# Weight tiles 89 to 168 in loads of four tiles into four adjacent slots, in place of loads of two

## The edit

Tiles 65 to 88 stay in pairs. Tiles 89 to 168 come in 20 loads of 4 MB from an input `fours` (32 KB to a partition), each into four adjacent slots. Four groups of four slots take turns; a load waits for the use of all four tiles that held its slots, and TensorE waits for the whole load before the first of its tiles. Slots 14, 15, 16 and 17 are not in these groups; tiles 169 to 171 go into 16, 17 and 14, tile 172 into the first slot of a group. The order of the tiles in the stream and the arithmetic are the same.

```diff
 def weight_tiles(n):
-    return sum(t[0] != "rows" for t in STREAM[:min(n, PAIRED.start)]) + max(n - PAIRED.stop, 0)
+    return sum(t[0] != "rows" for t in STREAM[:min(n, PAIRED.start)]) + max(n - FOURS.stop, 0)
...
-PAIRED = range(65, TILES - 4)
+PAIRED, FOURS = range(65, 89), range(89, TILES - 4)
...
-RAW_SLOT += [16, 17] + [COUPLES[(len(PAIRED) // 2 + n) % len(COUPLES)][0] for n in range(2)]
-FULL_AT = [n - 1 if n in PAIRED and (n - PAIRED.start) % 2 else n for n in range(TILES)]
+
+GROUPS_OF_4 = [(0, 1, 2, 3), (6, 7, 8, 9), (10, 11, 12, 13), (18, 19, 4, 5)]
+GROUPS_OF_4.sort(key=lambda c: max(FOURS.start - 1 - RAW_SLOT[::-1].index(k) for k in c))
+for n in range(len(FOURS) // 4):
+    RAW_SLOT.extend(GROUPS_OF_4[n % 4])
+RAW_SLOT += [16, 17, 14] + [GROUPS_OF_4[len(FOURS) // 4 % 4][0]]
+FULL_AT = [n - (n - PAIRED.start) % 2 if n in PAIRED else n - (n - FOURS.start) % 4 if n in FOURS else n for n in range(TILES)]
...
+    four = {c[0]: at(f"four{c[0]}", [P, 4 * TILE], f32, raw_at[c[0]]) for c in GROUPS_OF_4}
...
-            if n in PAIRED:
+            if n in PAIRED or n in FOURS:
                 first += TILE * (n - FULL_AT[n])
-                return couple[RAW_SLOT[FULL_AT[n]]][:, first:first + columns]
+                return (couple if n in PAIRED else four)[RAW_SLOT[FULL_AT[n]]][:, first:first + columns]
...
             for n in range(41, TILES):
-                if n not in PAIRED:
+                if n not in PAIRED and n not in FOURS:
                     load(n)
                 elif n == FULL_AT[n]:
-                    for m in (n, n + 1):
+                    for m in range(n, n + (2 if n in PAIRED else 4)):
                         wait_tile(sp, RAW_BEFORE[m])
-                    sp.dma_start(couple[RAW_SLOT[n]][:, :], couples[(n - PAIRED.start) // 2]) \
-                        .then_inc(raw_full[RAW_SLOT[n]], 16)
+                    dest, src = (couple, couples[(n - PAIRED.start) // 2]) if n in PAIRED else \
+                        (four, fours[(n - FOURS.start) // 4])
+                    sp.dma_start(dest[RAW_SLOT[n]][:, :], src).then_inc(raw_full[RAW_SLOT[n]], 16)
```

More of the change, by code:

```diff
@@ L122, with emit @@
 RAW_USE = [RAW_SLOT[:n + 1].count(RAW_SLOT[n]) for n in range(TILES)]
-def emit(nc, xT, x_near, x_rows, x_own, weights, couples, small, blocks, c_raw_in, norm_final, out):
+def emit(nc, xT, x_near, x_rows, x_own, weights, couples, fours, small, blocks, c_raw_in, norm_final, out):
     f32, f32r, i32 = mybir.dt.float32, mybir.dt.float32r, mybir.dt.int32
@@ L1711, in given @@
         return nc.dram_tensor(name, shape, f32, kind="ExternalInput").ap()
-    args = [given("xT", (4, P, 4, SEQ)), given("x_near", (VT, D_MODEL)), given("x_rows", (4, P, D_MODEL)), given("x_own", (P, 2, NW)), given("weights", (weight_tiles(TILES), P, TILE)), given("couples", (len(PAIRED) // 2, P, 2 * TILE)), given("small", (P, C_SMALL)),
+    args = [given("xT", (4, P, 4, SEQ)), given("x_near", (VT, D_MODEL)), given("x_rows", (4, P, D_MODEL)), given("x_own", (P, 2, NW)), given("weights", (weight_tiles(TILES), P, TILE)), given("couples", (len(PAIRED) // 2, P, 2 * TILE)), given("fours", (len(FOURS) // 4, P, 4 * TILE)), given("small", (P, C_SMALL)),
             given("blocks", (P, C_BLOCKS)), given("c_in", (P, 2, PAIRS, GCH)), given("norm_final", (2, 2 * NW)),
@@ L1749, in lay_out_weights @@
     couples = tiles[first:first + len(PAIRED)].reshape(-1, 2, P, TILE).transpose(0, 2, 1, 3).reshape(-1, P, 2 * TILE)
-    return np.concatenate([tiles[:first], tiles[first + len(PAIRED):]]), np.ascontiguousarray(couples)
+    last = first + len(PAIRED)
+    fours = tiles[last:last + len(FOURS)].reshape(-1, 4, P, TILE).transpose(0, 2, 1, 3).reshape(-1, P, 4 * TILE)
+    return np.concatenate([tiles[:first], tiles[last + len(FOURS):]]), np.ascontiguousarray(couples), \
+        np.ascontiguousarray(fours)
 def pooling_matrices(core):
@@ L1770 @@
      pool_scale, w_out, norm_ffn, w_gate, w_up, w_down) = [a[0] for a in given]
-    weights, couples = lay_out_weights(w_in, w_glu, w_pool, w_out, w_gate, w_up, w_down)
+    weights, couples, fours = lay_out_weights(w_in, w_glu, w_pool, w_out, w_gate, w_up, w_down)
     def by_row(v):
@@ L1807 @@
         x_own = np.ascontiguousarray(by_half(x[OWN * core:OWN * (core + 1)]).reshape(P, 2, NW))
-        in_maps.append({"xT": xT, "x_near": near, "x_rows": np.ascontiguousarray(seen.reshape(4, P, D_MODEL)), "x_own": x_own, "weights": weights, "couples": couples, "small": small, "blocks": blocks, "c_in": c_in,
+        in_maps.append({"xT": xT, "x_near": near, "x_rows": np.ascontiguousarray(seen.reshape(4, P, D_MODEL)), "x_own": x_own, "weights": weights, "couples": couples, "fours": fours, "small": small, "blocks": blocks, "c_in": c_in,
                         "norm_final": by_half(np.asarray(norm_final)).reshape(2, 2 * NW)})
```

## What the kernel has to compute

```python
h = rms_norm(h_res, norm_mix)
proj = h @ w_in                                   # 2048 x 2048
u, v = proj[..., :1024], proj[..., 1024:]
y_ssm = s5_mixer(u, ...)                          # scan over positions, then g * sigmoid(g @ w_glu + b_glu)
y_pool = pool_mixer(v, w_pool, b_pool, pool_scale)
h_res = h_res + concatenate([y_ssm, y_pool]) @ w_out
h = rms_norm(h_res, norm_ffn)
ff = silu(h @ w_gate) * (h @ w_up)                # 2048 x 5632, twice
h_res = h_res + ff @ w_down                       # 5632 x 2048
out = rms_norm(h_res, norm_final)
```

## Where the time went without the edit

| | |
|---|---|
| time, median of 3 runs | 621.89 us (620.42 to 622.12) |
| the profiled execution's own time | 624.99 us |
| its span, slowest core (all cores) | 623.4 us (616.8 to 623.4) |
| PE busy | 503.9 us, 81% |
| chain that ended last: PE, DMA, DVE | 38%, 35%, 14% |
| of it DMA couple<-couples | 32% |
| couple<-couples | 52 issues, 2048 KB each, 51.0 us from issue to landing |
| raw<-weights | 65 issues, 1024 KB each, 13.1 us |
| mean DMA rate | 306 GB/s |

### One profiled run, no edit

One profiled execution on the slowest core, in us unless ns is written; L12 is line 12 of the kernel. 1 busy time (PEld: TensorE's weight loads), 2 busy tenths in 40 slices (PEclk: granted clock), 3 DMA queues, 4 the chain that ended last, 5 costly groups with the idle time before them and its releaser, 6 DMA issues.

```text
span 623.4 us, 8591 instructions; the slowest of 8 cores (616.8 to 623.4 us)
## 1 busy us (share of the span) xinstructions
PE 503.9 (81%) x3298; PEld 300.0 (48%) x3298; DVE 191.5 (31%) x515; ACT 92.0 (15%) x154; POOL 3.9 (1%) x8
## 2 busy tenths in 40 slices
PE   5999999998877399998758667677887868785884
PEld 2776776776534144655344443524444343443521
DVE  4787895999898712000000000000000000000001
ACT  3640575111301022000000000000000000000011
POOL 0010000000000000000000000000000000000000
PEclk9799999999898579999897888977777777878877
DMA  8988994159799999999999999999999999999991
GB/s 230 332 262 292 329 325 151 68 166 340 250 323 328 353 336 300 326 340 345 340 337 343 336 340 339 339 342 340 342 345 337 345 335 336 340 342 334 347 329 61
DMA packets 19159, 190.82 MB, mean 306 GB/s; under 512 B 2144, under 2 KB 2144, under 8 KB 2912
## 3 DMA queue, kind: packets, MB, share of 16 engines
q1 hardware_dynamic: 19120, 190.28, 90.7%
HBM read 189.74 MB, written 0.52 MB: 305 GB/s over the span
## 4 chain that ended last, share of the span: by engine, by line
PE 38%; DMA 35%; DVE 14%; issue 7%; another core or an unknown queue 3%; ACT 2%; DVEq 0%; SPq 0%; ACTq 0%
DMA couple<-couples 32%; PE ps L1476 28%; DMA raw<-weights 2%; DMA xs<-xT 2%; PE ps L1499 1%; PE ps L1534 1%; DVE lam_tmp L859 1%; PE ps L1645 1%; DVE hT L859 1%; PE ps L1647 1%; PE ps L1646 1%; DVE lam L1090 1%; DVE ZT L859 1%; DVE lam L859 1%
## 5 line engine op out<-in xcount | busy, mean ns | idle before, releaser
L1476 PE MATMUL ps<-couple,H 128*64 128x256 f32 x1088 | 154.8, 448 | 56.0 <-DMA couple<-couples 55.9
L1476 PEld LDWEIGHTS ps<-couple,H 128*64 128x64 f32 x1088 | 103.9, 161 | 110.3 <-issue 76.6
L1367 DVE SCALAR_TENSOR_TENSOR fr<-ps,fin,sl 128x256 f32<-128x256 f32 x11 | 5.3, 484 | 342.5 <-PE ps L1476 342.5
L1476 PE MATMUL ps<-couple,F 128*64 128x512 f32 x288 | 85.0, 744 | 20.1 <-DMA couple<-couples 20.1
L1476 PEld LDWEIGHTS ps<-couple,F 128*64 128x64 f32 x288 | 26.7, 166 | 67.3 <-issue 67.2
L1645 PE MATMUL ps<-w_hi,H_hi 128*128 128x512 f32 x128 | 54.5, 426 | 3.2 <-DVE w_lo L890 2.7
L1647 PE MATMUL ps<-w_hi,H_lo 128*128 128x512 f32 x128 | 50.8, 397 | 0.0
L1646 PE MATMUL ps<-w_lo,H_hi 128*128 128x512 f32 x128 | 50.8, 397 | 0.0
L1476 PE MATMUL ps<-raw,H 128*64 128x256 f32 x320 | 35.1, 380 | 0.0
L1645 PEld LDWEIGHTS ps<-w_hi,H_hi 128*128 128x128 f32 x128 | 24.6, 192 | 13.9 <-issue 8.9
L722 ACT COPY F<-ps 128x256 f32<-128x256 f32 x11 | 4.1, 372 | 183.7 <-PE ps L1484 183.7
(11 more groups left out here) (166 smaller groups left out, 401.2 us busy)
## 6 DMA issues: line engine op xcount, KB each, us to landing
couple<-couples SPq DMA_DIRECT2D x52, 2048.0 KB, 51.0
raw<-weights SPq DMA_DIRECT2D x65, 1024.0 KB, 13.1
xs<-xT SPq DMA_DIRECT2D x4, 1024.0 KB, 14.4
raw<-x_rows SPq DMA_DIRECT2D x4, 1024.0 KB, 12.7
bb<-blocks SPq DMA_DIRECT2D x1, 1536.0 KB, 12.9
near<-x_near SPq DMA_DIRECT2D x1, 640.0 KB, 6.7
c_in<-c_in SPq DMA_DIRECT2D x1, 512.0 KB, 16.9
res_row<-x_own SPq DMA_DIRECT2D x1, 512.0 KB, 8.2
```

Of the source, the lines that this page charges most:

```text
L1367: nc.vector.scalar_tensor_tensor(out=fr[r % 2][:, :], in0=ps[:, 4 + r % 2, 0:NW // 2], scalar=fin2[:, 4:5], in1=sl[r % 2][:, :], op0=mult, ...
L1476: ins = mm(ps[OWN * h:OWN * h + OWN, bank, at_:at_ + n], stationary, moving[:, n * h:n * h + n], start=first, stop=last)
```

## Forecast, written ahead of the run

The prediction took the DMA stream to bound the kernel from about 300 us on. A tail 4.0 to 5.4 us longer, less 1.5 us for larger rows, gave +2.5 to +3.9 us: 625.0 us, range 621.8 to 627.2.

## Measured

Run time went up by 0.56%.

The changed kernel took 1.0056 times the time of the kernel before, with a 95% interval of 1.0038 to 1.0074. On 621.89 us that is 3.5 us more (2.4 to 4.6), or 625.4 us. The forecast was 625.0 us, 3.1 us more. The medians over all 21 executions of each kernel are 627.67 us (622.35 to 650.6) and 621.89 us (619.74 to 625.23), further apart than the ratio says, because in some executions the cores of one die run at a lower clock and take longer, and these are left out of all ratios here. The profiled execution of the changed kernel took 622.91 us, among its shortest, so its span of 621.3 us must not be set against the 623.4 us of before as if that were the effect.

A forecast was written before the change was run, and what follows sets the result against it.

The forecast's parts named there:

- from a DMA tail into a TensorE tail: At the end, tile 165 begins only when 168 has landed, leaving TensorE eight down tiles and a turn; 4.0 to 5.4 us later.
- The middle hides the longer wait: In the middle of the stream, four tiles take some 9 us of matmuls against 12.4 us of transfer, hiding the wait.
- The queue stayed full: In the DMA stream, look-ahead shrinks from nine couples to four loads, about 12 MB still queued, so no gap expected.
- The size of the tail: After the last large load lands, 18.5 to 19.9 us of TensorE work, ending the last matmul 4.0 to 5.4 us later.
- The term for the stream: Over the 246 us of the stream, rows of 32 KB in place of 16 KB would save 1.5 us.
- The way to the other side: Larger rows speed the stream by 2.7%, giving 6.6 us minus the tail's 4, so 619.3 us; chance of faster 0.11.

## Review

### Why the prediction was right, and where it wasn't

**The cause, and it was forecast: the last load of 4 MB turns the end from a DMA tail into a TensorE tail.** Before, TensorE did tiles 165 and 166 while 167 and 168 were still on their way. After, it gets all four at once and has eight tiles left when the last large load lands, and the turn of a block of activations between them. The kernel took 3.5 us more (2.4 to 4.6), and the runs show from both sides that this load is the cause. With only that last load put back into two of 2 MB, the other nineteen loads of 4 MB kept, the kernel took 0.9986 of the time before (0.9955 to 1.0016) in place of 1.0056 (1.0038 to 1.0074). With the kernel before and one wait more, so that TensorE began tile 165 only with tile 168 there, it took 1.0086 (1.0055 to 1.0116).

**The middle hides the longer wait, as forecast.** The prediction set about 9 us of matmuls for four tiles against 12.4 us of transfer. With the kernel before and bursts of four tiles in the middle alone the time was 0.998 (0.996 to 0.9999). The queue stayed full too: the DMA share is 0.99 to 1.01 from 250 to 550 us on core 0 of the changed kernel.

**The size of the tail was set somewhat high.** The prediction laid 18.5 to 19.9 us of TensorE after the landing of the last large load and called it 4.0 to 5.4 us more than before. In the trace of the changed kernel it is 17.1 us on core 0 (595.94 to 613.05), and from the moment when TensorE gets that load to the end of the span it is 24.8 us as a mean of the cores, against 21.7 us on the six cores of before that can be read: 3.1 us more. The prediction added up matmul times of the slowest core of before, whose granted clock was 0.63 for the first 16 matmuls and 0.81 from 600 us on. That was what this core was granted in this execution. In the changed kernel's trace TensorE ran its last 32 matmuls without a pause at a granted clock of 1.00, that is 2.4 GHz, in 7.04 us on every core, where the prediction had 9.2. With the single wait put into the kernel before, core 1 ran them at 0.81 in 8.58 us and needed 19.5 us from the landing on, as the prediction had it, and that kernel's 5.3 us more (3.4 to 7.2) agree with the forecast tail. So the sum holds for a core at 0.81 and is too long for one at 1.00; no run shows what decides which of them a core has.

The first 16 matmuls ran slowly in the changed kernel, 5.75 us on core 0 at a granted clock of 0.63 after a wait of 2.59 us. The Trainium skill, "TensorE: Matmul & The Clock Gate", section "HAM oscillation — how this bites in real kernels", says that a wait for DMA between bursts can throttle the clock so that the next burst starts slow; the 5.75 us agree. But a wait of that length did not always cost: on core 0 of the kernel before one of 2.55 us was followed by 16 such matmuls in 3.65 us at 1.00, and on its core 5 one of 2.01 us by 5.75 us at 0.63. By an estimate from rows at full clock, the eight tiles and the turn take 3.65 + 0.44 + 3.65 + 7.04 = 14.8 us, against 12.8 us from the start of tile 167 to the last matmul on core 0 of before (597.70 to 610.50). That would make 2.0 us of the 3.1 work and the rest clock; this was not tried apart.

**The term for the stream had no ground.** The prediction took 1.5 us off for rows of 32 KB, since core 5 of before moved 337 GB/s where loads of 1 and 2 MB mix and 341 where only pairs run. With the changed kernel's slots and waits but rows of 16 KB the time was 1.0067 (1.0044 to 1.0091), not to be told from 1.0056 (1.0038 to 1.0074), and the middle ran at 343.9 GB/s against 343.1. A gain as small as 1.5 us is not excluded by these intervals, but nothing shows it. The difference of 4 GB/s between two stretches of one execution is no larger than that between two executions of the same loads: at 250 to 300 us, which the change does not touch, the mean of the cores was 337.6 GB/s in one profile and 341.5 in the other. A tail set long and a gain that nothing shows offset each other, so it is in part luck that the sum of 3.1 us came so close to 3.5: the tail alone, 4.0 to 5.4 us, would have come out above it. The Trainium skill, "HBM Reference", section "Specifications (TRN2)", gives about 358 GB/s to each core when both cores of a pair stream; the 338 to 344 GB/s measured here lie 4 to 6% below it.

**The way to the other side, a stream 2.7% quicker by its rows, did not come.** It would have needed 6.6 us from the transfers, and the rows gave nothing that could be measured. Its premise was read from core 5 as 331 to 340 GB/s; the stretches it names have 331, 337 and 341. The 331 is from 200 to 250 us, where the eight cores of the same kernel moved between 316 and 339 GB/s, so such a difference says nothing of the rows.

### What to carry to other kernels

In a stream that is bound by DMA, as here, the size of a load could grow in the middle at no measured cost, as TensorE finished a load within the transfer of the next. Towards the end it should shrink, because what is left to compute when the last large load lands is added to the time. Price that tail at more than one clock: the last 32 matmuls took 7.04 us on cores at 1.00 and about 8.6 us on cores at 0.81, and the first 16 behind the wait 5 to 6.6 us in place of 3.65. Before crediting a gain in rate, compare the rates of two executions in a stretch that the change doesn't touch.

### What the runs showed of the hardware

Rows of 16 and 32 KB to a partition moved the weights at the same rate, within what two executions differ by, with all eight cores streaming: 343.9 and 343.1 GB/s as means of the cores at 450 to 580 us.

Longer bursts with longer pauses did not lower TensorE's clock: with bursts of four tiles the granted clock was 0.88 at 450 to 580 us as a mean of the cores, and the same kernel with bursts of two had 0.81. That is one profile of each, and it isn't claimed as a gain. After a single pause of 7.7 us, though, it was low: a granted clock of 0.57, close to the lower level of 1.2 GHz, over the 6.4 us behind it.

Without any pause, the same 32 matmuls of 128x512 took 7.04 us at a granted clock of 1.00 on the cores of the changed kernel, and 8.58 to 8.61 us at 0.81 on cores of the kernel before and of that kernel with the single wait. So a stretch without waits can also run below full clock.
